# A pick's place lookup split between VectorE and POOL, and the last queries' loads spread over units

## What was changed

`best_of` now goes on to the one-hot comparison on VectorE and signals `parted`. POOL does the rest: the product with the indices, three halving additions and a last one, then the sum of the two parts (the first is scaled by 128 ahead of it, for gather tiles) and the conversion. The next pick's `halves_of` waits for `picked` before it overwrites `i16f`. In SyncE's program the four h2t loads of the last queries are issued one a unit, the first two U loads in two later units, the first load of gates at query 12 instead of 8, and one h2 load at unit 131 instead of 124. In `dots_in` the units 120 to 127 take 25 rows instead of 36; the 11 others move into the loop.

```diff
-PICK = 2 * TOP16 + 6
+PICK = 2 * TOP16 + 3
+PLACE = 6
...
+        dve.wait_ge(picked, number)
+        if scaled:
+            nc.vector.tensor_scalar(self.i16f[:, 0, :], self.i16[:, 0, :], float(P), None, ALU.mult)
+            nc.vector.tensor_copy(self.i16f[:, 1, :], self.i16[:, 1, :])
+        else:
+            nc.vector.tensor_copy(self.i16f[:], self.i16[:])
...
+    def places_of(self, pool, step, parted, number, ids, picked, keep_e12=None):
+
+        nc = self.nc
+        both = [P, 2, TOPK, TOPK]
+        pool.wait_ge(parted, number + 1)
+        nc.gpsimd.tensor_tensor(self.oh[:], self.oh[:], self.i16f[:].unsqueeze(2).to_broadcast(both), ALU.mult).then_inc(step, 1)
+        pool.wait_ge(step, PLACE * number + 1)
+        for n, w in enumerate((8, 4, 2)):
+            nc.gpsimd.tensor_tensor(self.oh[:, :, :, 0:w], self.oh[:, :, :, 0:w], self.oh[:, :, :, w:2 * w], ALU.add).then_inc(step, 1)
+            pool.wait_ge(step, PLACE * number + 2 + n)
+        pair = [self.oh[:, :, :, w:w + 1] for w in range(2)]
...
+            nc.gpsimd.tensor_tensor(self.e12[:].unsqueeze(3), pair[0], pair[1], ALU.add).then_inc(step, 1)
+            pool.wait_ge(step, PLACE * number + 5)
+            nc.gpsimd.tensor_tensor(self.e12[:, 0, :], self.e12[:, 0, :], self.e12[:, 1, :], ALU.add).then_inc(step, 1)
+            pool.wait_ge(step, PLACE * number + 6)
+            nc.gpsimd.tensor_copy(ids, self.e12[:, 0, :]).then_inc(picked, 1)
...
-               **{s: 5 for s in range(120, 124)}, **{s: 4 for s in range(124, 128)}, 128: 2, 129: 6, 130: 2,
+               **{s: 4 for s in range(120, 124)}, **{s: 3 for s in range(124, 127)}, 128: 2, 129: 6, 130: 2,
...
-                if d == 124:
+                if d == 131:
...
-                if kind == "query" and g == NG - 1 and j == 4:
+                if kind == "query" and g == NG - 1 and 4 <= j < 4 + ND:
+                    i = j - 4
                     sp.wait_ge(st_h2t, 16 * ND)
-                    for i, t in enumerate(DENSE):
-                        sp.dma_start(h2t[:, :, i * P:(i + 1) * P], T["h2t"][t].rearrange("p (k n) -> p k n", k=DC)).then_inc(h2t_in, 16)
-                    for s in range(2):
-                        sp.dma_start(ut_in[:, s, :], T["peer_u"][0, s * P:(s + 1) * P, :]).then_inc(u_in[s], 16)
-                if kind == "query" and g == NG - 1 and j == 8:
+                    sp.dma_start(h2t[:, :, i * P:(i + 1) * P], T["h2t"][DENSE[i]].rearrange("p (k n) -> p k n", k=DC)).then_inc(h2t_in, 16)
+                if kind == "query" and g == NG - 1 and j in (9, 10):
+                    s = j - 9
+                    sp.dma_start(ut_in[:, s, :], T["peer_u"][0, s * P:(s + 1) * P, :]).then_inc(u_in[s], 16)
+                if kind == "query" and g == NG - 1 and j == 12:
...
             for s in range(NU):
+                for number, slot in enumerate(pick_slot):
+                    if slot == s:
+                        places(number, pick_tile[number], number % PH)
                 while s > pick_slot[0] and sent < dots_before[s + 1] + R:
                     gather(sent)
```

More of the change, by code:

```diff
@@ L25 @@
 AX_X = mybir.AxisListType.X
+AX_XY = mybir.AxisListType.XY
 P = 128
@@ L1337, in counted, with halves_of @@
         return link
-    def halves_of(self, dve, step, number, halves):
+    def halves_of(self, dve, step, picked, number, halves, scaled):
         nc, link = self.nc, self.counted(dve, step, number, 0)
@@ L1343, in halves_of @@
         self.top16(link, halves, [self.v16[:, a, :] for a in range(2)], [self.i16[:, a, :] for a in range(2)])
-        nc.vector.tensor_copy(self.i16f[:], self.i16[:])
+        dve.wait_ge(picked, number)
[4 more added lines that the diff above has]
+            nc.vector.tensor_copy(self.i16f[:], self.i16[:])
         square = [P, TOPK, TOPK]
@@ L1347, in halves_of, with best_of @@
                                      self.v16[:, 1, :].unsqueeze(1).to_broadcast(square), ALU.add))
-    def best_of(self, dve, step, number, shifted):
+    def best_of(self, dve, step, parted, number, shifted):
         nc, link = self.nc, self.counted(dve, step, number, TOP16 + 1)
@@ L1353, in best_of @@
         self.top16(link, [self.cand[:].rearrange("p a b -> p (a b)")], [self.vs[:]], [self.ic[:]])
-        nc.vector.tensor_tensor(shifted, self.vs[:], self.vs[:, 0:1].to_broadcast([P, TOPK]), ALU.subtract)
-    def places_of(self, dve, step, number, ids, picked, keep_e12=None):
-        nc, link = self.nc, self.counted(dve, step, number, 2 * TOP16 + 1)
         nc.vector.tensor_scalar(self.part[:, 0, :], self.ic[:], 4, None, ALU.logical_shift_right)
@@ L1362, in places_of @@
         both = [P, 2, TOPK, TOPK]
-        link(nc.vector.tensor_tensor(self.oh[:], self.partf[:].unsqueeze(3).to_broadcast(both),
-                                     self.iota.unsqueeze(1).unsqueeze(1).to_broadcast(both), ALU.is_equal))
-        link(nc.vector.tensor_tensor(self.oh[:], self.oh[:], self.i16f[:].unsqueeze(2).to_broadcast(both), ALU.mult))
-        if keep_e12 is not None:
[L1367 to L1375, removed]
+        nc.vector.tensor_tensor(self.oh[:], self.partf[:].unsqueeze(3).to_broadcast(both),
+                                self.iota.unsqueeze(1).unsqueeze(1).to_broadcast(both), ALU.is_equal).then_inc(parted, 1)
@@ new lines, in best_of @@
+        nc.vector.tensor_tensor(shifted, self.vs[:], self.vs[:, 0:1].to_broadcast([P, TOPK]), ALU.subtract)
+    def places_of(self, pool, step, parted, number, ids, picked, keep_e12=None):
[8 more added lines that the diff above has]
+        pair = [self.oh[:, :, :, w:w + 1] for w in range(2)]
+        if keep_e12 is not None:
+            nc.gpsimd.tensor_tensor(keep_e12.unsqueeze(3), pair[0], pair[1], ALU.add).then_inc(step, 1)
+            pool.wait_ge(step, PLACE * number + 5)
+            nc.gpsimd.memset(self.hold[:, 1:2], 0.0).then_inc(step, 1)
+            pool.wait_ge(step, PLACE * number + 6)
+            nc.gpsimd.memset(self.hold[:, 1:2], 0.0).then_inc(picked, 1)
+        else:
+            nc.gpsimd.tensor_tensor(self.e12[:].unsqueeze(3), pair[0], pair[1], ALU.add).then_inc(step, 1)
+            pool.wait_ge(step, PLACE * number + 5)
+            nc.gpsimd.tensor_tensor(self.e12[:, 0, :], self.e12[:, 0, :], self.e12[:, 1, :], ALU.add).then_inc(step, 1)
+            pool.wait_ge(step, PLACE * number + 6)
+            nc.gpsimd.tensor_copy(ids, self.e12[:, 0, :]).then_inc(picked, 1)
@@ L1582, in tail @@
         late_head_in = [sem(f"tl_late_head_in{b}") for b in range(4)]
+        parted, place_step = sem("tl_parted"), sem("tl_place_step")
         picked, pick_step, used, dots_done, gelu_done, ex_in, ex_done = (
@@ L1824, in weigh, with places @@
                 nc.gpsimd.tensor_tensor(into, into, gp[:, (s // OCT) % 2, :, s % OCT, :], ALU.mult).then_inc(w_done, 1)
+            def places(number, t, h):
+                if t in DENSE:
+                    i, at = DENSE.index(t), slice(h * TOPK, (h + 1) * TOPK)
+                    if h == 0 and i >= 2:
+                        pool.wait_ge(pk_t, i - 1)
+                    picker.places_of(pool, place_step, parted, number, None, picked, e12[i % 2][:, :, at])
+                else:
+                    at = half_of(GATHER.index(t)) + h * TOPK
+                    picker.places_of(pool, place_step, parted, number, keep.ids[:, at:at + TOPK], picked)
             sent = 0
             for s in range(NU):
+                for number, slot in enumerate(pick_slot):
+                    if slot == s:
+                        places(number, pick_tile[number], number % PH)
                 while s > pick_slot[0] and sent < dots_before[s + 1] + R:
@@ L1842, in _ @@
                 gather(n)
+                behind = n - RD - 3 - PICK_GAP
+                if behind in pick_rows:
+                    gi, j = pick_rows[behind]
+                    places(number_of(gi, j), GATHER[gi], j)
                 ahead = n - RD - 4 + 12
@@ L2011, in turn_picks @@
                 pe.wait_ge(gwd_done, i + 1)
+                pe.wait_ge(picked, PH * (pick_tile.index(DENSE[i]) // PH + 1))
                 c = turn_at[i]
@@ L2391, in finish, with first_pick @@
                 nc.vector.scalar_tensor_tensor(out=x2, in0=x2, scalar=ss[:, 0, 2:3], in1=gfin, op0=ALU.mult, op1=ALU.mult).then_inc(fin_done, 1)
-            def first_pick(number):
+            def first_pick(number, scaled):
                 b = number % 4
@@ L2399, in first_pick, with pick @@
                     dve.wait_ge(late_head_in[b], 16 * ((number - first) // 4) + 16)
-                picker.halves_of(dve, pick_step, number, [heads[:, b, a, :] for a in range(2)])
-            def pick(number, shifted, between, ids=None, keep_e12=None):
-                first_pick(number)
+                picker.halves_of(dve, pick_step, picked, number, [heads[:, b, a, :] for a in range(2)], scaled)
+            def pick(number, shifted, between, scaled):
+                first_pick(number, scaled)
                 if between:
```

(10 more changed lines are left out.)

## The program it belongs to

```python
s = jnp.einsum('thpd,hpkd->thpk', q, keys)
v1, i1 = lax.top_k(s[:, :, 0], PEER_TOPK)
v2, i2 = lax.top_k(s[:, :, 1], PEER_TOPK)
cand = (v1[..., :, None] + v2[..., None, :]).reshape(T, PEER_HEADS, PEER_TOPK * PEER_TOPK)
vs, ic = lax.top_k(cand, PEER_TOPK)
e1 = jnp.take_along_axis(i1, ic // PEER_TOPK, axis=-1)
e2 = jnp.take_along_axis(i2, ic % PEER_TOPK, axis=-1)
ids = e1 * N_KEYS + e2
gw = jax.nn.softmax(vs, axis=-1)
...
act = jax.nn.gelu(jnp.einsum('tkd,td->tk', u_tab[ii], xi))
return jnp.einsum('tk,tkd->td', gi * act, v_tab[ii])
```

## Baseline

| | before |
|---|---|
| median of 3 runs, us | 4370.15 |
| the profiled execution's own time, us | 4376.66 |
| its span in the profile, us | 4375.0 |
| PE busy, us (share) | 3967.7 (91%) |
| DVE (VectorE) busy, us (share) | 2953.4 (68%) |
| POOL busy, us (share) | 1541.9 (35%) |
| ACT (ScalarE) busy, us (share) | 1040.8 (24%) |
| HBM read, MB | 1048.12 |

### Its profile

One profiled execution on the slowest core, in us unless ns is written; L12 is line 12 of the kernel. 1 busy time (PEld: TensorE's weight loads), 2 busy tenths in 40 slices (PEclk: granted clock), 3 DMA queues, 4 the chain that ended last, 5 costly groups with the idle time before them and its releaser, 6 DMA issues.

```text
span 4375.0 us, 41693 instructions
## 1 busy us (share of the span) xinstructions
PE 3967.7 (91%) x12950; PEld 2141.3 (49%) x12950; DVE 2953.4 (68%) x6616; ACT 1040.8 (24%) x2316; POOL 1541.9 (35%) x1524
## 2 busy tenths in 40 slices
PE   6999998899999988689776799999999999999993
PEld 1444446666655555456454344444444444444441
DVE  0111116743325897799886888988998989886778
ACT  0111112334411155567552111111111111111110
POOL 0000000100000015422455565665655655665553
PEclk8999998769999999899988899999999999999997
DMA  8111125622247349876799999999999999999995
GB/s 298 76 49 54 54 80 152 192 59 76 64 125 222 107 152 370 307 245 216 264 338 327 392 377 346 375 366 375 372 380 371 378 370 376 375 378 376 367 354 220
DMA packets 558252, 1134.97 MB, mean 259 GB/s; under 512 B 44364, under 2 KB 305996, under 8 KB 552928
## 3 DMA queue, kind: packets, MB, share of 16 engines
q0 software_dynamic: 187312, 680.61, 41.0%
q1 hardware_dynamic: 355768, 408.99, 28.0%
q10 hardware_dynamic: 14976, 43.00, 2.5%
HBM read 1048.12 MB, written 84.33 MB: 259 GB/s over the span
## 4 chain that ended last, share of the span: by engine, by line
PE 55%; DVE 13%; DMA 4%; issue 3%; SPq 1%; POOL 1%; ACT 0%; DVEq 0%; POOLq 0%; ACTq 0%
PE tl_ps L2069 19%; PE tl_ps L2085 19%; PE tl_ps L1911 4%; PE tl_ps L1981 4%; PE tl_ps L2061 2%; PE tl_ps L1929 2%; DVE late L2363 2%; DVE tl_ps L2371 1%; PE tl_ps L1954 1%; DVE tl_hot_or_fin L2447 1%; POOL late L1812 1%; DMA big<-in_peer_u 1%; PE tl_ps L1885 1%; SPq L1720 1%; DMA late<-in_peer_u,ids 1%
## 5 line engine op out<-in xcount | busy, mean ns | idle before, releaser
L2085 PE MATMUL tl_ps<-big 128*128 128x512 f32 x2048 | 906.2, 596 | 20.2 <-POOL big L1824 16.6
L2069 PE MATMUL tl_ps<-big 128*128 128x512 f32 x2048 | 903.8, 594 | 0.0
L1812 POOL DMA_INDIRECT late<-in_peer_u,ids x536 | 556.5, 1038 | 832.7 <-DVE late L2363 652.0
L1812 POOL DMA_INDIRECT late<-in_peer_v,ids x536 | 541.6, 1010 | 507.7 <-DVE tl_ps L2371 275.6
L2085 PEld LDWEIGHTS tl_ps<-big 128*128 128x128 f32 x2048 | 381.7, 191 | 456.0 <-issue 438.4
L2069 PEld LDWEIGHTS tl_ps<-big 128*128 128x128 f32 x2048 | 380.9, 191 | 431.3 <-issue 431.3
L2371 DVE SCALAR_TENSOR_TENSOR tl_ps<-late,big,tl_ps 128x1024 f32<-128x1024 f32 x410 | 527.8, 1287 | 35.7 <-DVE tl_ps L2371 0.9
L2363 DVE SCALAR_TENSOR_TENSOR late<-late,tl_ps 128x1024 f32<-128x1024 f32 x408 | 475.1, 1216 | 1.5 <-DMA late<-in_peer_u,ids 0.7
L1911 PE MATMUL tl_ps<-big 128*128 128x384 f32 x1152 | 399.0, 497 | 2.9 <-DVE tl_route_or_g L2329 2.3
L387 PE MATMUL pj_ps_z<-big,late 128*128 128x512 f32 (+1 forms) x864 | 352.2, 567 | 8.5 <-DMA big<-in_w_in 7.8
L2270 ACT COPY big<-tl_ps 128x512 f32<-128x512 f32 x256 | 149.4, 584 | 868.8 <-PE tl_ps L2061 868.4
(11 more groups left out here) (341 smaller groups left out, 4711.9 us busy)
## 6 DMA issues: line engine op xcount, KB each, us to landing
big<-in_peer_u SPq DMA_DIRECT2D x128, 512.0 KB, 7.2
big<-in_peer_v SPq DMA_DIRECT2D x128, 512.0 KB, 9.2
big<-in_w_merge SPq DMA_DIRECT2D x72, 512.0 KB, 4.0
s_g<-late ACTq DMA_DIRECT2D x32, 1024.0 KB, 6.4
tl_route_or_g<-s_g SPq DMA_DIRECT2D x32, 1024.0 KB, 21.0
big<-in_w_peer_q SPq DMA_DIRECT2D x48, 512.0 KB, 7.3
big<-in_w_branch SPq DMA_DIRECT2D x72, 256.0 KB, 4.4
late<-in_w_ada SPq DMA_DIRECT2D x8, 2048.0 KB, 8.0
```

The costliest lines, as they stand in the source:

```text
L1812: nc.gpsimd.indirect_dma_start(ring[slot_of[n]], None, table[0], bass.IndirectOffsetOnAxis(ap=keep.ids[:, at:at + 1], axis=0)).then_inc(ro ...
L2069: mm = nc.tensor.matmul(ps_a, utt[:, s % 2, k, :], h2t[:, k, :], start=(k == 0), stop=(k == DC - 1))
L2085: mm = nc.tensor.matmul(ps_o[v % 2][:, b, :], w[:, slot, i * P:(i + 1) * P], vch[:, slot, b * 512:(b + 1) * 512], start=(c == 0), stop=(c ...
```

## Forecast, written ahead of the run

The prediction took TensorE to bound the loop and VectorE most stretches of the weight units. Gains of 33 (lookup), 6 (rows) and 26 us (loads) summed to 65 us: 4305 us, 4265 to 4350 in 8 of 10 cases.

## Timing with the edit

Change in run time: -0.9%.

| | before | after |
|---|---|---|
| median, us | 4373.56 (4 runs) | 4332.86 (4 runs, 4325.91 to 4340.54) |
| ratio, 95% interval | | 0.991 [0.9885, 0.9934] |
| span of the profiled execution, us | 4375.0 | 4338.9 |
| DVE busy, us | 2953.4 | 2870.2 |
| POOL busy, us | 1541.9 | 1825.4 |

What follows compares the result with a forecast made beforehand.

Steps and rivals of the forecast that it cites:

- The lookup: Weight units: product and sum leave VectorE in 48 picks, 66 us less; half counted as gain, 33 us.
- POOL's answer in time for the next pick: Picks: a lookup takes POOL an estimated 4 us, and VectorE should hardly wait before the next pick overwrites its inputs.
- The danger that the prediction named: In 48 picks, gathers queued behind POOL's lookup come late: 106 us more waiting, 4444 us in all; slower given 0.08.
- The 11 rows: Output units: 11 row additions leave VectorE, worth 6 us, as TensorE's own work is the floor there.
- The loads: Last queries: loads issued one a unit on SyncE hide nearly all of TensorE's wait for query weights, 26 us.
- The loop sets the rest: From 2460 us on TensorE sets the pace; the change cannot shorten the 128-step loop, which only starts earlier.

## Review

### Why the prediction was right in direction and too large in size

The prediction was 4305 us, 65 us faster; 4332.86 us were measured, inside its range of 4265 to 4350. The main cause of the gain is that each of the three parts shortens what TensorE waits for in the weight units, and the three add up: with the lookup moved to POOL alone the kernel took 0.9963 of its time before, with 11 rows fewer in the output units alone 0.9965, with the spread loads alone 0.9981. That is 16 + 15 + 8 = 39 us, and all three together measured 0.991, 39 us. Two of them, the lookup and the rows, take work off VectorE's backlog; the loads only shorten a wait for weights. Each of the three terms of the prediction's sum was mis-sized.

- *The lookup, 33 us foretold, 16 measured.* The prediction took 66 us off VectorE and counted half. The step that failed is that POOL's work costs VectorE nothing. Of the 66 us, 31 came back as longer VectorE instructions (the 128x384 addition 558 to 901 ns, the dot product 1222 to 1325 ns), and VectorE's waits for gathered rows grew from 29 to 56 us. Half was the right share where few gathered rows run: over the first 24 picks the kernel gained 15 us of 33. Over the next 22, beside many rows, it lost 2 to 5 us. With POOL's product and additions left out the kernel took 0.9879 where the changed one took 0.9912: POOL's share costs some 14 us, by the traces nearly all of it beside those rows. How these split between longer instructions and late gathers stays open. That POOL's time can cost by itself is shown: with 15 small additions in place of the product VectorE's instructions kept their length, a lookup kept POOL 6.7 us instead of 4.9, and the kernel took 0.9974.
- *POOL's answer in time for the next pick, foretold.* This held, although a lookup took POOL 4.9 us in the mean and 3.6 to 9.4 us, where 4 us were estimated: VectorE waited 2.9 us in all for it. But the margin is small: where a lookup kept POOL 6.7 us, that wait was 37 us. The danger that the prediction named, gathers that come late behind the lookup, was real but worth 27 us more of waiting and not 106.
- *The 11 rows, 6 us foretold, 15 measured.* The step that failed is that TensorE's own work is the floor in the output units. It was not, from the first of these units at 2117 us on: with the rows gone these units ran 6.05 us apart in place of 7.3, with no wait in them, and the wait ahead of the last tiles' transposes fell from 20.0 to 12.7 us. The 11 rows were 11 x 1.28 = 14 us of VectorE's work, and next to all of it had been on the path: from the first of these units to the first query unit the time fell from 82.9 to 69.3 us.
- *The loads, 26 us foretold, 8 measured.* The step that failed is that the order of SyncE's issues was the limit. With the loads spread and nothing else changed, TensorE's wait for query weights fell from 26.0 to 14.0 us only; in two traces of the changed kernel it was 18.8 and 14.4 us. Single issues still held the queue 13 to 20 us, and one set of weights took 48 us from issue to landing. The 16 DMA engines are busy all the time there (share 1.00 from 2250 to 2380 us), which makes them the likely limit. No run took load off them, so this isn't shown. It is not the whole reason either: in the loop they are as full, and an issue mostly takes 0.33 to 0.43 us.
- *The loop sets the rest, foretold.* This held within 4 us: from its first product to the end it took 1998.0 us before and 1994.2 after (4375.0 - 2377.0 and 4338.9 - 2344.7). The 11 rows more and 24 lookups less on VectorE there made no larger difference.

The mistakes went both ways, 17 and 18 us too much, 9 too little. That the time still fell in the range is in part luck.

### What to carry to other kernels

Work that moves from VectorE to POOL isn't taken off VectorE in full: look which VectorE instructions will run beside it and read both operands from SBUF, and what already waits in POOL's queue, here the gathers. Judge such a move by stages: here it gained 15 us in one and lost some in the next. An engine that trails by a backlog can set the pace even where another looks nearly full; the idle microsecond ahead of each unit names it, and here work taken out there paid almost in full. Before reordering loads, read the DMA share of the stretch: where it is near 1.00, a smoother order can leave much of the wait in place, here 14 of 26 us.

### What the hardware showed that was not expected

VectorE and POOL slowed each other. The VectorE instructions with two SBUF operands got longer beside POOL's lookup (558 to 901 ns, 688 to 718, 1222 to 1325), an addition with one operand in PSUM did not (553 and 550 ns), and neither did the loop's dot products, which read one operand from PSUM (1216 ns before and after). POOL paid as well: 1649 ns for its product in the weight units instead of 1279; in the loop, beside VectorE instructions that read PSUM, the same product took 1282 ns. The small additions that stood in for it took 220 ns at best and up to 1312. The trace of the kernel before already held a sign of this: VectorE's own product of the lookup took 692 ns in the weight units and 796 ns in the loop, where POOL multiplies blocks of 128x512.

The Trainium skill says in "SBUF — State Buffer", section "Who interferes with whom", that a VectorE instruction with two SBUF inputs contends with a GpSimd instruction that reads SBUF, and that one with at most one SBUF input, outside certain fast modes, does not. The traces agree on both: 901 against 558 ns, and 550 against 553.

DMA issues on SyncE's queue were no cheap instructions here: in the last queries a single one held the queue up to 19.76 us, while most in the loop took 0.33 to 0.43 us, with the DMA engines as busy. The Trainium skill says in "DMA: Bandwidth & Descriptors", section "Issuing engines are not separate DMA queues", that DMAs of SyncE, ScalarE and GpSimd run on the same 16 DMA engines and interleave. The trace agrees: from 2180 to 2420 us the queue of POOL's gathers took 61.9% of those engines' time, and the queues of the SyncE and ScalarE loads and stores 25.3% and 12.1%.
